# Two RWKV chunk inversions taken together in a fused pair of scans, with VectorE transposing the inverse

## The chip, the cores and the metric

One core of one Trainium2 chip runs the whole layer as one program. The metric is the device time of one execution in microseconds (us); the median of three runs is given. Only the stage in which two recurrent scans run side by side is changed.

## What is computed

The layer mixes tokens with two bidirectional recurrences over 256 context and 2048 latent tokens, then applies a mixture of experts. The changed stage is the two recurrences. Cut to its core, the reference is:

```python
def hgrn2_chunk_scan(q, k, v, logf, s0):        # 4 heads of 128, both directions
    def step(s, inp):
        bc = jnp.cumsum(ff, axis=-2)
        o_inter = jnp.einsum('nbhcd,nbhde->nbhce', qq * jnp.exp(bc), s)
        scores = jnp.einsum('nbhtd,nbhsd,nbhtsd->nbhts', qq, kk, decay)
        o = o_inter + jnp.einsum('nbhts,nbhse->nbhte', scores, vv)
        s_new = jnp.exp(blast[..., 0, :])[..., None] * s + jnp.einsum(...)
def rwkv7_scan(r, w, k, v, kk, a, s0):          # 8 heads of 64, both directions
    def step(s, inp):
        sa = jnp.einsum('nbhij,nbhj->nbhi', s, kkt)
        s = s * wt - sa * (kkt * at) + vt * kt
        return s, jnp.einsum('nbhij,nbhj->nbhi', s, rt)
```

The kernel computes the RWKV recurrence in chunks of 64 tokens. Within a chunk the state feeds back on itself, which becomes a triangular 64 x 64 system A per head. Its inverse R is grown by levels: R starts as identity plus the blocks of A next to the diagonal, and at level l = 1 to 5 the blocks of size 2^l are joined, R += R A_l R. Before level 5 all of R lies in diagonal blocks of at most 32 x 32.

## The kernel before, in words

The stage is `scans` (L1676). It has 18 turns (`HG_STEPS`); a turn is one HGRN step of 128 tokens and two RWKV steps of 64. Every engine runs its own in-order stream. `both_scans` (L1666) merges, per engine, the generator of the HGRN step (`HgrnScan`) with those of the two RWKV steps (`RwkvScan`, step 2k in the first half of the turn, 2k + 1 in the second). The generators yield places between 0 and 1, and `side_by_side` (L1256) always continues the one with the lowest place; so the order on each engine is written out at build time, and the waits between engines are semaphores. The last turns' body runs as a hardware loop over pairs of turns. d is the direction (0 forward, 1 backward), and everything is done for both.

**RWKV, one step** (order in `RW_ORDER`, L1326). `gram0` and `gram1` (L1460; L1462 without outputs) multiply the operands of a chunk into PSUM, and VectorE masks them into A and the rho, kappa products (`mask`, L1603). GpSimd cuts A into levels (`pool`, L1584), one 128 x 256 product per level and direction, six levels. `inverse` at level 0 (L1614) makes R; `turn` (L1471) multiplies R by the identity on TensorE, and ScalarE copies the transposed R out (L1539). For each level 1 to 5, `cross` (L1483) makes A_l R on TensorE, ScalarE copies it to X (L1544), and `grow` multiplies X and R twice: once for R (L1491) and, up to level 4, once for the transposed R (L1494). VectorE adds both halves (L1620; L1622 at level 5). Meanwhile the chain of the step before, n - 1, runs through the gaps: `rhs` (L1404, L1406), `solve` (L1415), `out` (L1425 to L1429), `state` (L1442, L1444) on TensorE, with ScalarE copies after the first three (L1522, L1528, L1534) and two VectorE operations on the state (L1628, L1630). The last step's chain runs after the last turn.

**HGRN, one step.** ScalarE takes the logarithm of the decays (L365), VectorE's scans sum them (L519), ScalarE makes exponentials from them (L374 to L377, after an activation table load), and GpSimd scales k and q by these (L405, L408). Then there are 16 tasks (`HG_TASKS`), two per level. A task is a VectorE difference (L494), two ScalarE exponentials (L384, L385), two GpSimd products (L418, L419), 16 score matmuls on TensorE (L437) and a VectorE copy under a mask (L502, L506, L510). At the end of the turn come `out` and `state` of HGRN (L467 to L478) and VectorE's update of its state (L531). The table `HG_GAPS` (above L1650) says at which place among the RWKV operations each of the 16 tasks stands.

**Loads.** SyncE loads a step's RWKV operands (`rw_operands`, 514 KB per direction) and tokens two steps ahead of need, as soon as the state of step n - 2 is done (`sync`, L1372 to L1378), and the HGRN operands between.

**Constants.** `masks` (L237) makes level masks of 128 columns on VectorE and copies 64-column quadrants out of them; TensorE waits for `zero_dve` (L1384), which comes after it.

## Time and profile before

| | |
|---|---|
| median of 3 runs | 4881.15 us (4879.82 to 4886.01) |
| the profiled execution, its own time | 4879.35 us |
| its span in the trace | 4877.7 us |
| TensorE busy over the span | 4263.4 us, 87% |
| VectorE, ScalarE, GpSimd busy | 2149.1, 1193.9, 1490.9 us |
| the scans' block | from 1453.2 us to about 2955 us |

The span is cut by stages that follow each other; the scans' block is the one from 1453.2 us on. Busy time of TensorE is modelled from the starts of its matmuls, which overlap each other. In the tables of waits, "issue" is idle time for which the trace shows no releaser. A line such as `64*64 64x64` says that a matmul uses a 64 x 64 corner of the array on 64 moving columns; a float32 matmul shows as two instructions.

### The profile page before, as it was taken

To read this page: it belongs to the slowest core of one execution; us is meant where nothing else is said; L and a number is where in the kernel's file an instruction comes from. 1 tells how busy PE (TensorE), PEld (TensorE's weight loads), DVE (VectorE), ACT (ScalarE), POOL (GpSimd) and SP (SyncE) were. 2 spreads that over 40 slices of the span, in tenths; PEclk is the share of its full clock that TensorE was granted. 3 is DMA by queue.
4 is the path that set the end of the run, shared out by engine and by line. 5 is a ranking of instruction groups with operands and counts; after the bars stand their busy time and mean duration, and the time that the engine had idled before them with its cause. 6 is when DMAs were issued, how large, how long until landed. Compare 5 with 4: busy or idle time off the path is not lost. (4 is left out here: it accounts for less than half of the span.)

```text
span 4877.7 us, 121761 instructions
## 1 busy us (share of the span) xinstructions
PE 4263.4 (87%) x46754; PEld 2903.1 (60%) x46754; DVE 2149.1 (44%) x3961; ACT 1193.9 (24%) x3062; POOL 1490.9 (31%) x1863
## 2 busy tenths in 40 slices
PE   2999979999987898888888885887699999998997
PEld 0777856667657888888888883444333333333333
DVE  1111146777754555555555554888311111111115
ACT  0000034444433333333343332322000000000000
POOL 0000001111113565656565563442422222221220
PEclk7999989999999999999999997988799999999999
DMA  9411145665652322232322225442776899999877
GB/s 291 176 64 55 46 150 190 201 198 195 203 160 78 96 78 89 76 98 77 98 76 80 78 76 164 137 135 88 286 301 241 358 385 388 381 391 402 336 283 293
DMA packets 320464, 914.75 MB, mean 188 GB/s; under 512 B 72336, under 2 KB 171024, under 8 KB 270640
## 3 DMA queue, kind: packets, MB, share of 16 engines
q1 hardware_dynamic: 266192, 759.98, 44.2%
q0 software_dynamic: 46944, 131.97, 7.5%
q10 hardware_dynamic: 6912, 16.78, 0.9%
q8 instruction: 319, 5.23, 0.5%
q14 instruction: 97, 0.79, 0.1%
HBM read 951.09 MB, written 209.17 MB: 238 GB/s over the span
## 5 line engine op out<-in xcount | busy, mean ns | idle before, releaser
L2525 PE MATMUL exp_gate_up<-exp_w_gate,exp_rows_and_rowsT 128*64 128x512 f32 x1664 | 741.7, 602 | 51.2 <-DMA exp_w_up<-in_moe_w_up_dram 50.1
L2525 PE MATMUL exp_gate_up<-exp_w_up,exp_rows_and_rowsT 128*64 128x512 f32 x1664 | 742.5, 603 | 0.0
L2525 PEld LDWEIGHTS exp_gate_up<-exp_w_gate,exp_rows_and_rowsT 128*64 128x64 f32 x1664 | 229.0, 139 | 536.7 <-issue 536.5
L1584 POOL TENSOR_TENSOR rw_A_level<-rw_A_rho_beta,const_level_masks 128x256 f32<-128x256 f32 x432 | 371.5, 880 | 490.4 <-DVE rw_A_rho_beta L1603 294.1
L744 PE MATMUL rwp_product<-rwp_hT,rwp_w_rw 128*128 128x256 f32 (+1 forms) x2016 | 444.7, 384 | 0.0
L744 PEld LDWEIGHTS rwp_product<-rwp_hT,rwp_w_rw 128*128 128x128 f32 (+1 forms) x2016 | 381.4, 190 | 61.5
L897 PE MATMUL hgp_product<-hgp_hT,const_w_hg 128*128 128x256 f32 x1728 | 393.7, 383 | 15.8 <-DMA hgp_hT<-s_hT 15.8
L2476 DVE TENSOR_TENSOR exp_hidden<-exp_hidden,exp_gate_up 64x512 f32<-64x512 f32 x104 | 71.9, 692 | 750.8 <-ACT exp_hidden L2457 750.8
L2550 PE MATMUL exp_down<-exp_w_down,exp_hiddenT 128*64 128x512 f32 x1664 | 380.0, 598 | 1.4
L897 PEld LDWEIGHTS hgp_product<-hgp_hT,const_w_hg 128*128 128x128 f32 x1728 | 326.5, 192 | 70.5 <-DMA hgp_hT<-s_hT 16.2
L1620 DVE TENSOR_TENSOR rw_inverse<-rw_inverse,rw_inverse_bank 128x512 f32<-128x512 f32 x288 | 197.2, 685 | 316.6 <-PE rw_inverse_bank L1494 315.4
L2457 ACT ACTIVATE exp_hidden<-exp_gate_up 64x512 f32<-64x512 f32 x104 | 61.3, 589 | 974.8 <-PE exp_gate_up L2525 974.8
L2434 POOL DMA_INDIRECT s_yb<-exp_out,exp_row_slot x104 | 103.8, 998 | 612.9 <-PE exp_rows_turned L2510 486.5
L1491 PE MATMUL rw_inverse_bank<-rw_inverse,rw_X 64*64 64x64 f32 x5760 | 236.5, 221 | 35.7 <-ACT rw_X L1544 22.4
L894 PE MATMUL hgp_product<-const_w_hg,hgp_hT 128*128 128x512 f32 x576 | 253.4, 595 | 2.0 <-DVEq L882 2.0
L2079 PE MATMUL read_projected<-read_w_out,read_mixT 128*128 128x512 f32 x512 | 237.2, 624 | 4.5 <-DVE read_w_out L1944 2.9
L1544 ACT ACTIVATE rw_X<-rw_inverse_bank 128x256 f32<-128x256 f32 x360 | 135.6, 381 | 425.2 <-PE rw_inverse_bank L1483 418.7
L1483 PE MATMUL rw_inverse_bank<-rw_inverse,rw_A_level 64*64 64x64 f32 x5760 | 216.9, 222 | 19.9 <-DVE rw_inverse L1620 11.5
L1491 PEld LDWEIGHTS rw_inverse_bank<-rw_inverse,rw_X 64*64 64x64 f32 x5760 | 200.3, 135 | 53.3 <-issue 45.0
L2550 PEld LDWEIGHTS exp_down<-exp_w_down,exp_hiddenT 128*64 128x64 f32 x1664 | 121.3, 136 | 184.9 <-issue 178.9
L2525 PEld LDWEIGHTS exp_gate_up<-exp_w_up,exp_rows_and_rowsT 128*64 128x64 f32 x1664 | 229.0, 139 | 0.0
L1494 PE MATMUL rw_inverse_bank<-rw_X,rw_inverse 64*64 64x64 f32 x4608 | 192.4, 218 | 26.2 <-issue 26.1
(401 smaller groups left out, 7711.0 us busy)
## 6 DMA issues: line engine op xcount, KB each, us to landing
exp_w_gate<-in_moe_w_gate_dram SPq DMA_DIRECT2D x208, 1024.0 KB
exp_w_up<-in_moe_w_up_dram SPq DMA_DIRECT2D x208, 1024.0 KB
exp_w_down<-in_moe_w_down_dram SPq DMA_DIRECT2D x104, 2048.0 KB
s_rw_in<-prep_operands SPq DMA_DIRECT2D x72, 514.0 KB, 4.1
rw_operands<-s_rw_in SPq DMA_DIRECT2D x72, 514.0 KB, 5.3
rw_tokens<-s_rw_tm SPq DMA_DIRECT2D x144, 192.0 KB, 6.1
hg_qkf<-s_hg_in SPq DMA_DIRECT2D x36, 768.0 KB, 7.9
mod_w<-in_w_mod_dram SPq DMA_DIRECT2D x24, 1024.0 KB, 26.1
```

Source lines behind the costliest of these rows:

```text
L744: mm = nc.tensor.matmul(mp[o % 2][0:width, 0:GROUP], w_in[:, k, c0 - 5 * D_HG:c0 - 5 * D_HG + width], hT[b][:, k, :], start=(k == 0), stop ...
L894: mm = nc.tensor.matmul(self.mp[o % 4][:], self.hT[b][:, k, j * P:(j + 1) * P], self.w[:, k, c0:c0 + D_HG], start=(k == 0), stop=(k == KD ...
L897: mm = nc.tensor.matmul(self.mp[o % 4][:, 0:GROUP], self.w[:, k, c0:c0 + P], self.hT[b][:, k, :], start=(k == 0), stop=(k == KD - 1))
L1483: i = nc.tensor.matmul(self.pa[d][q, 0, j, :], self.al[d][l % 2][q, j, :], self.rt[u][d][q, 1, j, :], start=True, stop=True)
L1491: i = nc.tensor.matmul(self.pa[d][q, 0, j, :], self.x[d][q, j, :], self.rt[u][d][q, 0, j, :], start=True, stop=True)
L1494: i = nc.tensor.matmul(self.pa[d][q, 1, j, :], self.rt[u][d][q, 0, j, :], self.x[d][q, j, :], start=True, stop=True)
L1544: nc.scalar.activation(self.x[d][:], self.pa[d][:, 0], ACT.Copy).then_inc(s["x_ready"], 1)
L1584: nc.gpsimd.tensor_tensor(self.al[d][l % 2][:], self.ar[u][d][:, :, 0, :], self.K["lvc"][:, d, l, :].unsqueeze(1).broadcast_to([P, NPAIR, ...
L1620: V.tensor_tensor(rt[:], rt[:], self.pa[d][:], ALU.add).then_inc(s["r_ready"], 1)
L2079: mm = self.nc.tensor.matmul(self.py[j][:], self.mT[:, k, :], self.w_out[:, k, j * 512:(j + 1) * 512], start=(k == 0), stop=(k == KD - 1))
L2525: i = nc.tensor.matmul(pgu[u][q:q + BLK], xT[:, k, r * BLK:(r + 1) * BLK], w[r][:, k, :], start=(k == 0), stop=(k == KD - 1))
L2550: i = nc.tensor.matmul(pd[u][c * 64 + x:c * 64 + x + BLK], hT[u][:, k, x:x + BLK], wd[r][:, k, c * 512:(c + 1) * 512], start=(k == 0), sto ...
```

## The change

A **couple** is the two RWKV steps of one turn. Their inversions run together: every level operation on GpSimd, ScalarE and VectorE is one instruction of 512 columns per direction, where there were two of 256, and `cross` and `grow` issue 32 matmul instructions per direction in a row. TensorE no longer makes the transposed R: `turn` is gone, and so is the second half of `grow` (L1494). Instead VectorE transposes R into `rT` with one instruction of 512 columns after level 0 and after each of levels 1 to 4. The chain of the state (`rhs` to `state`) for both steps of a couple runs one turn behind, steps a and b in one turn; after the last turn the chains of two steps are left. The chain has its own copy of a part of the operands (`chain_operands`, 258 KB per direction and step), loaded apart. HGRN's tasks stand in pairs: two tasks at each of eight places. `masks` builds 64-column masks directly.

```diff
-RW_ORDER = ("gram0 rhs gram1 turn cross1 solve grow1 cross2 out grow2 cross3 grow3 state cross4 grow4 cross5 grow5").split()
+RW_ORDER = ("gram0a gram0b rhs_a gram1a gram1b solve_a cross1 grow1 out_a cross2 grow2 state_a cross3 grow3 rhs_b "
+            "cross4 grow4 solve_b cross5 out_b grow5 state_b").split()
...
+    def load_rows(self, sp, m):
+        for v in range(2):
+            for d in range(2):
+                s = self.s[d]
+                wait(sp, s["grams"], 4 * m)
+                sp.dma_start(self.row[v][d][:], ...)
...
+    def load_chain(self, sp, m, v):
+        n = 2 * m + v
...
             wait(sp, s["s_ready"], n - 1)
...
-        def turn(d):
-            s = self.s[d]
-            pe.wait_ge(s["r_ready"], 6 * n + 1)
-            pe.wait_ge(s["masked"], 2 * n + 2)
-            pe.sem_inc(self.turns, 1)
-            for j, q in heads:
-                i = nc.tensor.matmul(self.pa[d][q, 1, j, :], self.rt[u][d][q, 0, j, :], K["idc"][q, :], start=True, stop=True)
-            i.then_inc(s["t_psum"], 1)
...
         def cross(d, l):
...
-            for j, q in heads:
-                i = nc.tensor.matmul(self.pa[d][q, 0, j, :], self.al[d][l % 2][q, j, :], self.rt[u][d][q, 1, j, :], start=True, stop=True)
+            for v, j, q in both_heads:
+                i = nc.tensor.matmul(self.pa[d][q, v, j, :], self.al[d][l % 2][q, v, j, :], self.rT[d][q, v, j, :], start=True, stop=True)
...
         def grow(d, l):
...
-            for j, q in heads:
-                i = nc.tensor.matmul(self.pa[d][q, 0, j, :], self.x[d][q, j, :], self.rt[u][d][q, 0, j, :], start=True, stop=True)
-            if l < 5:
-                for j, q in heads:
-                    i = nc.tensor.matmul(self.pa[d][q, 1, j, :], self.rt[u][d][q, 0, j, :], self.x[d][q, j, :], start=True, stop=True)
+            for v, j, q in both_heads:
+                i = nc.tensor.matmul(self.pa[d][q, v, j, :], self.x[d][q, v, j, :], self.r[u][d][q, v, j, :], start=True, stop=True)
...
+        def turned(d, l):
             s = self.s[d]
-            dve.wait_ge(s["s_psum"], n)
-            wait(dve, s["s_ready"], n - 1)
+            dve.wait_ge(s["grown"], 5 * m + l + 1)
+            V.transpose(flat(self.rT[d][:]), flat(self.r[u][d][:])).then_inc(s["r_ready"], 1)
...
+        at = {0: ("gram0b", 2.6), 1: ("gram1a", 2.7), 2: ("cross1", 1.2), 3: ("grow1", 1.2), 4: ("grow2", 1.2), 5: ("grow3", 1.2)}
...
+        steps = [(f"gram{k}{x}", 1.6, lambda d, k=k, v=v: mask(d, k, v)) for k in range(2) for v, x in enumerate("ab")]
+        steps += [("gram1a", 2.7, lambda d: inverse(d, 0)), ("gram1b", 2.8, lambda d: turned(d, 0))]
+        for l in range(1, 6):
+            steps.append((f"grow{l}", 1.6, lambda d, l=l: inverse(d, l)))
+            if l < 5:
+                steps.append((f"grow{l}", 1.7, lambda d, l=l: turned(d, l)))
...
+HG_GAPS = [rw_gap(x) + 0.001 * k for x in "cross1 out_a grow2 cross3 rhs_b grow4 cross5 grow5".split() for k in range(2)]
+HG_AT = ([(0.0, 0.0), (0.015, 0.01), (HG_SUM, rw_time("gram0b", 1, 1.7)), (HG_ENDS, rw_time("gram0b", 1, 1.8)), (0.09, rw_time("gram1b", 1, 0.0))]
+         + [(hg_time(t), g) for t, g in enumerate(HG_GAPS)] + [(HG_OUT, 1.0), (2.0, 2.1)])
...
         for u in range(2):
             k = 2 * g + u
-            two = itertools.chain(shifted(r(eng, 2 * k, 0), 0.0, 0.5), shifted(r(eng, 2 * k + 1, 1), 0.5, 0.5))
-            side_by_side(two, in_gaps(h(eng, k, u)))
+            side_by_side(r(eng, k, u), in_gaps(h(eng, k, u)))
```

In `masks`, the 128-column products per level and the twelve copies of quadrants into the 64-column masks go; one subtraction and one product per direction over 6 x 64 columns take their place.

## Rows read from the trace of the kernel before

**Rows 1.** Busy time by engine from the third turn's end to the last turn's (columns named)

```profile
core 0: us, PE busy (x) PEld busy (x) DVE busy (x) ACT busy (x) POOL busy (x), PEclk, DMA share, GB/s
1675.00:2946.00 1271.00, 1125.29 (x28928) 1043.12 (x28930) 692.98 (x1216) 474.47 (x1260) 756.53 (x900) 1.00 0.28 81
```

**Rows 2.** Timeline, VectorE: the HGRN state updates that end the first, third and last turn

```profile
1527.58 1.12 DVE L531 SCALAR_TENSOR_TENSOR hg_state<-hg_state,hg_decay_chunk,hg_state_psum 128x128 f32<-128x128 f32 x4 [1.31 <-PE hg_state_psum L478]
...
1674.99 1.12 DVE L531 SCALAR_TENSOR_TENSOR hg_state<-hg_state,hg_decay_chunk,hg_state_psum 128x128 f32<-128x128 f32 x4 [2.97 <-PE hg_state_psum L478]
...
2945.83 1.12 DVE L531 SCALAR_TENSOR_TENSOR hg_state<-hg_state,hg_decay_chunk,hg_state_psum 128x128 f32<-128x128 f32 x4 [3.04 <-PE hg_state_psum L478]
```

**Rows 3.** Groups by line, TensorE, in the 15 turns of rows 1

```profile
L1494 PE MATMUL rw_inverse_bank<-rw_X,rw_inverse 64*64 64x64 f32 x3840 | 160.3, 218 | 23.1 <-issue 23.1
...
L1471 PE MATMUL rw_inverse_bank<-const_ident,rw_inverse 64*64 64x64 f32 x960 | 39.1, 223 | 8.5 <-DVE rw_kappas L1603 5.6 <-issue 2.6
```

**Rows 4.** Timeline, TensorE, in one turn (start us, us, operation)

```profile
2005.84 1.09 PE L467 MATMUL hg_out_psum<-hg_v,hg_scores 64*64 64x128 f32 x16
...
2009.86 1.96 PE L1460 MATMUL rw_inverse_bank<-rw_operands 64*64 64x128 f32 x32
2011.65 0.28 PE L1404 MATMUL rw_chain_bank<-rw_state,rw_operands 64*64 64x64 f32 x4
...
2013.52 1.92 PE L1460 MATMUL rw_inverse_bank<-rw_operands 64*64 64x128 f32 x32
...
2023.07 0.69 PE L437 MATMUL hg_score_psum<-hg_qkf 128*64 128x64 f32 x16
2023.68 1.15 PE L1483 MATMUL rw_inverse_bank<-rw_inverse,rw_A_level 64*64 64x64 f32 x32
2024.66 0.28 PE L1425 MATMUL rw_chain_bank<-rw_state,rw_operands 64*64 64x64 f32 x4
...
2027.46 0.63 PE L1491 MATMUL rw_inverse_bank<-rw_inverse,rw_X 64*64 64x64 f32 x16
```

**Rows 5.** Waits of TensorE in the 15 turns (waiter, releaser: total us, times, longest)

```profile
PE rw_inverse_bank L1491 <- ACT rw_X L1544: 19.6, 13, 1.7
...
PE rw_inverse_bank L1483 <- ACT rw_inverse L1539: 2.6, 11, 0.3
```

**Rows 6.** Groups by line in the same 15 turns, GpSimd and VectorE

```profile
L419 POOL TENSOR_TENSOR hg_scaled_qk<-hg_qkf,hg_exponent 128x256 f32<-128x256 f32 x210 | 186.3, 887 | 0.0
...
L1620 DVE TENSOR_TENSOR rw_inverse<-rw_inverse,rw_inverse_bank 128x512 f32<-128x512 f32 x240 | 164.2, 684 | 256.7 <-PE rw_inverse_bank L1494 255.7
...
L1614 DVE TENSOR_TENSOR rw_inverse<-rw_A_level,const_ident 128x256 f32<-128x256 f32 x60 | 48.5, 825 | 6.6 <-POOL rw_A_level L1584 6.6
L405 POOL TENSOR_TENSOR hg_decay_to_end<-hg_qkf,hg_decay_to_end 128x512 f32<-128x512 f32 x30 | 44.9, 1498 | 14.5 <-ACT hg_decay_chunk L377 14.5
L519 DVE TENSOR_TENSOR_SCAN hg_logf_sum<-const_chunk_starts,hg_logf 128x512 f32<-128x512 f32 x30 | 41.3, 1417 | 0.3
...
L408 POOL TENSOR_TENSOR hg_decay_from_start<-hg_qkf,hg_decay_from_start 128x512 f32<-128x512 f32 x30 | 38.2, 1273 | 0.0
```

**Rows 7.** Timeline, ScalarE: table load, start of the next direction's decays, a 512-column copy

```profile
2018.39 1.28 ACT L374 ACT_TABLE_LOAD   x1
...
2021.75 0.62 ACT L374 ACTIVATE hg_decay_from_start<-hg_logf_sum 128x512 f32<-128x512 f32 x1
...
2040.00 0.60 ACT L390 ACTIVATE hg_k_tokens<-hg_state_psum 128x512 f32<-128x512 f32 x1 [0.62 <-PE hg_state_psum L452]
```

**Rows 8.** Timeline, VectorE: a memset and the first RWKV mask

```profile
1469.34 0.48 DVE L1717 MEMSET hg_state<- 128x512 f32 x1 [0.17 <-DVE const_spare L1384]
...
1470.95 0.80 DVE L1605 TENSOR_TENSOR rw_A_rho_beta<-rw_inverse_bank,const_before_upto 128x256 f32<-128x256 f32 x2
```

**Rows 9.** Groups by line, VectorE, 1440 to 1472 us: the masks

```profile
L275 DVE TENSOR_TENSOR const_level_masks<-mask_xor_float,mask_s_before_t 128x128 f32<-128x128 f32 x14 | 4.1, 292 | 0.5
```

**Rows 10.** Timeline, VectorE: the last state update of the last RWKV step

```profile
2954.22 0.42 DVE L1630 TENSOR_TENSOR rw_state<-rw_state,rw_operands 128x256 f32<-128x256 f32 x1
```

More of the change, by code:

```diff
@@ L253, in on_dve @@
         nc.vector.memset(K["eps"][:], 1e-19).then_inc(eps_ready, 1)
+        for h in range(2):
+            q = slice(h * RW_C, (h + 1) * RW_C)
+            nc.vector.tensor_copy(K["idc"][q, :], K["ident"][q, q])
+        nc.vector.memset(ge[:, 6, :], 0.0)
         dve.wait_ge(iota_done, 3)
@@ L1507, in pe @@
                 yield rw_time(name, d)
-                if name in chain:
-                    if not (isinstance(n, int) and n == 0) and (name != "out" or past_ctx):
-                        chain[name](d)
-                elif name == "turn":
-                    turn(d)
-                else:
-                    {"gram": gram, "cross": cross, "grow": grow}[name[:-1]](d, int(name[-1]))
-    def act(self, act, n, u, chain_only=False):
+                kind, v = name[:-2], "ab".find(name[-1])
@@ L1517, in act, with rhs @@
+                if kind in chain:
+                    c = 2 * m - 2 + v
+                    if with_output(m, 1) and (kind != "out" or with_output(c, RW_CTX)):
+                        chain[kind](d, v, c)
+                elif name[:-2] == "gram":
+                    gram(d, int(name[-2]), v)
+                else:
+                    {"cross": cross, "grow": grow}[name[:-1]](d, int(name[-1]))
+    def act(self, act, m, u, chain_only=False):
         nc = self.nc
-        def rhs(d):
+        def rhs(d, c):
@@ L1636, in dve @@
             return
-        steps = [("gram0", 1.6, lambda d: mask(d, 0)), ("gram0", 3.7, lambda d: inverse(d, 0)), ("gram1", 1.6, lambda d: mask(d, 1))]
-        steps += [(f"grow{l}", 1.6, lambda d, l=l: inverse(d, l)) for l in range(1, 4)]
-        if not (isinstance(n, int) and n == 0):
-            steps += [("state", 1.6, state)]
-        steps += [(f"grow{l}", 1.6, lambda d, l=l: inverse(d, l)) for l in range(4, 6)]
-        for name, later, f in steps:
-            for d in range(2):
-                yield rw_time(name, d, later)
-                f(d)
@@ L1648, in rw_gap @@
-def rw_gap(step, name):
-    return 0.5 * (step + RW_ORDER.index(name) / len(RW_ORDER))
-HG_GAPS = ([rw_gap(0, x) for x in "cross2 cross3 grow3 grow4 cross5 grow5".split()]
-           + [rw_gap(1, x) for x in "rhs turn cross1 cross2 grow2 cross3 grow3 grow4 cross5 grow5".split()])
-HG_AT = [(0.0, HG_GAPS[0] - 0.10), (0.09, HG_GAPS[0] - 0.01)] + [(hg_time(t), g) for t, g in enumerate(HG_GAPS)] + [(HG_OUT, 1.0), (2.0, 2.1)]
+        steps = [(f"gram{k}{x}", 1.6, lambda d, k=k, v=v: mask(d, k, v)) for k in range(2) for v, x in enumerate("ab")]
```

343 lines of the change are left out of this document (177 added, 166 removed).

## The prediction

> **What bounds it now.** I read first where the changed stage lies and how regular it is. The HGRN state updates that end each turn [rows 2] give the turn: from the end of the third turn (1674.99) to the end of the last (2945.83) are 15 turns, 84.7 us each; from the first turn's end to the third's are 147.4 us for two. In those 15 turns TensorE is busy 1125.3 of 1271 us at full clock, VectorE 693, ScalarE 474, GpSimd 757 [rows 1]: per turn 75.0, 46.2, 31.6 and 50.4 us. So TensorE's in-order stream sets the turn, and 9.7 us per turn it idles. The six kinds of wait that name a releaser (the longest and the shortest stand in [rows 5]; all are for X, the turned R, a mask, a sum or a load, none for the chain's copies) sum to 51.1 us, 3.4 per turn; the other 6.2 per turn is "issue", gaps of about 1 us in the middle of runs of equal matmuls, as before L1494 [rows 3]. What counts is therefore how many matmul instructions a turn has, and whether an engine beside TensorE makes it wait longer than those 3.4 us.
>
> **What an instruction costs.** The starts in [rows 4] give the pace: the rhs of both directions, 64 instructions, from 2011.65 to 2013.52, is 1.87 us, 0.029 us each. So 32 of 64 columns cost 0.93 (with a change of the operation's kind 0.98, from 2023.68 to 2024.66), 32 of gram 1.79 to 1.87 (2009.86 to 2011.65), both `out` 2.80, a task's scores 0.61, HGRN's out and state 4.02 per direction (2005.84 to 2009.86).
>
> **Removed from TensorE.** L1494 has 3840 and L1471 960 instructions in 15 turns [rows 3]: 256 + 64 = 320 per turn, 320 x 0.029 = **9.3 us per turn**, all on the engine that sets the turn. With 17% fewer of the 1929 matmuls per turn [rows 1], I let the issue gaps shrink likewise: 6.2 to 5.2.
>
> The Trainium skill ("Runtime: NRT & Kernel Launch", Instruction fetch mechanics) says that instructions come in blocks of 256 and that crossing a block is mostly hidden. If so, the gaps aren't bound to the count and stay; by that rule the time below would be 16 us higher. The trace shows gaps inside straight runs, which speaks against the rule here.
>
> **What remains of the work** is 59.9 us per turn: grams 7.4, rhs 3.7, solve 1.9, cross 9.3, grow 9.3, out 5.6, state 3.7, tasks 16 x 0.61 = 9.8, two transposes of HGRN 1.2, HGRN's out and state 8.0. The same sum with the 9.3 us is 69.2, against 75.0 busy: 5.8 us are changes between kinds and the end of the array's pipeline before each gap. Fewer changes and gaps after it: I take 3.2.
>
> **Added, beside TensorE.** VectorE: ten sums of 512 columns (0.684, L1620 [rows 6]) in place of sixteen and four of half the size, and ten transposes. The trace has no transpose. Nearest below is a 512-column memset, 0.48 us [rows 8]; nearest above the scan of the same shape, 1.42 (L519). It reads and writes one 512-column tile, so it is nearest to L1620: I take 0.7. VectorE stays near 46 us of a turn; nothing in the trace excludes that it takes longer.
>
> The Trainium skill ("VectorE: DVE Perf Modes", The three transpose paths) gives 311 ns for 128 x 128 in bf16. Taken four times for 512 columns, an estimate is 1.24 us, and the sum would rise by about 2 us per turn, 30 us in all.
>
> ScalarE copies 512 columns in 0.60 [rows 7] where it copied twice 256, and loses the four copies of the turned R. GpSimd's levels are twelve products of 512 columns at 1.27 to 1.50 (L408, L405) in place of twenty-four: no more than before. Loads: rows for a turn go out behind state_a of the turn before, some 40 us ahead; the chain's extra 258 KB pieces use queues that are 28% busy [rows 1]. I cost both at nothing; that cover would end only if a load took over 40 us. SyncE waits in the order state_a, grams, inputs used, state_b, each done in the turn before it is needed. GpSimd issues the stores of `out` between levels, as before.
>
> **New waits, by the written order.** Time runs from gram0a. gram0b waits for a mask in its bank: +0.5. VectorE then has both scans (1.4 each) before mask1a, so gram1b waits +1.3 in all. ScalarE makes the decays only after the first scan: table load 1.28, then about 1.8 per direction (2021.75 less 2018.39 is 3.36 for load, first direction and one copy [rows 7]), and the two rhs copies stand behind them: solve_a +0.7, with the table load not hidden. R at level 0 and its transpose come late on VectorE behind these: cross1 and grow1 +1.6. The largest is GpSimd. From the end of the first decays, at about 9.6, it has in a row: two products (2.8), level 1 twice (2.8), two products (2.8), task 2's (1.65, L418 and L419), level 2 twice, level 3 once (4.2), and only then task 3's 1.65: ready at 25.5. TensorE could start task 3 at 20.0: **+5**. Behind that GpSimd keeps ahead. Later: cross3 to grow3 0.1, cross4 behind the sum that VectorE makes only after task 8's scores +0.3, grow4 behind task 12's exponentials +0.3. Sum 9.8, of which I take 9.3 to show as longer turn (a gap in issue sometimes falls into a wait). The old 3.4 go.
>
> **Sum.** 59.9 + 3.2 + 5.2 + 9.3 = 77.6, say **77.5 us per turn**; 15 x 7.2 = 108 us less. The third turn has no `out` any more (its chain steps are context): 77.5 - 5.6 = 72. The second: TensorE has 35 us of RWKV and 3 of HGRN, with waits 51. Together 123 for 147.4, 24 less. The first is bound by latency: 1470.95 [rows 8] to 1527.58, 57 us for ten levels in a row; five levels of about 4.9 (cross 1.9, grow 1.9, sum and transpose not covered 1.1) and 17 for the rest make 42: 15 less. The masks: fourteen products of 0.29 (L275 [rows 9]), seven subtractions and twelve copies become two products and one subtraction of 384 columns; I estimate 6 us off the path to the first mask, if the loads are there (0 to 8). After the last turn a step's chain takes 2945.83 to 2954.22 [rows 10], 8 us, nothing beside it; a second one follows: +8.
>
> 108 + 24 + 15 + 6 - 8 = 145. The profiled execution took 4879.4, the median is 4881.15; the difference is within the three runs. 4881 - 145 = **4736 us**.
>
> **Bounds.** A turn between 73 (the head's waits mostly absorbed) and 82 (products on VectorE and GpSimd stretched, as L1614 takes 0.825 for 256 columns where L1620 takes 0.684 for 512 [rows 6]; transposes of 1.4) gives 15 x 11.7 = 176 to 15 x 2.7 = 40, with 38 from the rest: 4668 to 4803.
>
> **Rivals.**
> - *No new wait.* GpSimd and ScalarE get through the head in time, TensorE idles as before. Then a turn loses 9.3 + 1.0 = 10.3, 155 us in 15; with the 24 and 15 of the first three turns, 4 more for the same reason, 6 and -8 that is 196, 4685 us. For it: GpSimd works only 50 of 84.7 us. Against: its work isn't spread, it stands in one block after the scans. 0.19.
> - *Transposes of 1.2 to 1.8 us.* Sum and transpose of both directions stand in a row; cross3, cross4 and cross5 of direction 1 then come late. The cover is about 4.9, 3.4 and 4.0 us against 2.0 + 2T. At 1.5: 0.1 + 1.6 + 1.0 plus 1 at level 0, some 3.5 us per turn more, 4790. For it: no transpose in the trace. 0.12.
> - *Slower: VectorE's transpose takes several passes over four-byte elements.* The mechanism is the same row of waits; each further 1 us of T adds 2 us at each of levels 2, 3 and 4. The gain of 7.2 per turn is gone at T of about 2.3 to 2.5. At T = 4: 5.1 + 6.6 + 6 at the three levels and 3 at level 0, 20.7 per turn, so 98 us: 16 x 13.5 = 216 slower, 36 more in the first turns, about 5130. Against: the longest one-tile operation of this shape here takes 1.42. 0.05.
> - *The chain behind is what mattered.* If taking it off a step's path were the point, the trace should show waits of TensorE for L1522 to L1534's copies; there are none among the six kinds [rows 5]. So it gives nothing itself; that the change does what it says in its count of matmuls is in the text of the code. No chance of its own.
>
> **Chances.** Forecast 0.61; no new wait 0.19; dear transposes 0.12; slower 0.05; waits that just eat the gain (a turn of about 85 to 87, as when task 3's wait recurs at tasks 7 and 9) 0.03. About 0.2%, 10 us, is what can be told from no change: faster 0.92, same 0.03, slower 0.05. The range 4668 to 4803 holds the forecast, the second case and most of the third.
>
> **What would show it.** TensorE 320 matmuls per turn fewer; L1494 and L1471 gone; busy about 66 us per turn; the largest wait of TensorE for a releaser before a task's scores (L437) on GpSimd; waits of solve_a on ScalarE's rhs copy; a transpose on VectorE of 0.5 to 0.9 us; ten levels' chain of the first turn halved. Wrong would be: a transpose over 1.4, turns above 82, or waits on loads at gram0 or rhs.

## The result and the profile after

The changed kernel takes 4819.5 us (median; 4814.2 to 4830.7) against 4880.5 for the kernel before in the same comparison: ratio 0.9881, interval 0.986 to 0.990. It is faster by 61 us; 145 were forecast, and 4819.5 lies outside the range.

The update of HGRN's state ends each turn, as in [rows 2]. The timeline of VectorE in the changed kernel, first, third and last turn:

```profile
1512.43 1.12 DVE L525 SCALAR_TENSOR_TENSOR hg_state<-hg_state,hg_decay_chunk,hg_state_psum 128x128 f32<-128x128 f32 x4 [1.31 <-PE hg_state_psum L472]
...
1636.66 1.12 DVE L525 SCALAR_TENSOR_TENSOR hg_state<-hg_state,hg_decay_chunk,hg_state_psum 128x128 f32<-128x128 f32 x4 [2.27 <-PE hg_state_psum L472]
...
2883.21 1.12 DVE L525 SCALAR_TENSOR_TENSOR hg_state<-hg_state,hg_decay_chunk,hg_state_psum 128x128 f32<-128x128 f32 x4 [2.25 <-PE hg_state_psum L472]
```

With the first mask, now at 1466.06, and the last state update, now at 2899.72 (L1631), that gives:

| stretch | before | after | forecast of the difference | measured |
|---|---|---|---|---|
| up to the first mask | 1470.95 | 1466.06 | -6 | -4.9 |
| first turn | 56.6 | 46.4 | -15 | -10.3 |
| second and third | 147.4 | 124.2 | -24 | -23.2 |
| 15 turns | 1270.8 | 1246.6 | -108 | **-24.3** |
| chain after the last turn | 8.4 | 16.5 | +8 | +8.1 |
| stages behind | | | 0 | -5.0 |

One line misses by 84 us: a turn takes 83.1 us, not 77.5. What the 5 us of the stages behind come from I did not look into. The windows view over the 15 turns answers to [rows 1] (columns as there, the clock granted to TensorE ahead of the DMA share):

```profile
1636.66:2883.21 1246.55, 1006.63 (x24123) 942.43 (x24125) 737.62 (x1186) 441.98 (x1050) 735.32 (x720) 0.92 0.29 94
```

TensorE is busy 67.1 us a turn and idle 16.0, where it was idle 9.7 before; the clock is 0.92 where it was 1.00. TensorE's waits in the same 15 turns, against [rows 5]:

```profile
PE hg_score_psum L431 <- POOL hg_scaled_qk L413: 70.8, 19, 5.0
PE rw_inverse_bank L1490 <- issue: 37.9, 19, 3.3
PE rw_inverse_bank L1482 <- issue: 32.5, 22, 2.5
PE rw_inverse_bank L1469 <- issue: 31.1, 16, 3.3
PE rw_inverse_bank L1469 <- DVE rw_kappas L1602: 24.4, 23, 1.6
PE hg_score_psum L431 <- issue: 14.9, 7, 4.7
PE rw_chain_bank L1413 <- issue: 8.6, 12, 1.3
```

All waits with a named releaser sum to 107.9 us, 7.2 a turn; those named "issue" to 8.6 a turn (6.2 before). The first row is the one that was forecast: tasks' scores wait 4.7 us a turn for GpSimd. (In the first of the 15 turns the same wait of 4.73 us stands under "issue".)

What most stops named "issue" are, the DMA view shows, since the trace records the loading of instructions too. The queue q8 over the same 15 turns, kernel before and changed kernel (packets, MB, share):

```profile
q8 instruction: 245, 4.01, 1.4%
...
q8 instruction: 208, 3.41, 1.2%
```

Per packet TensorE runs 236 and 232 instructions (matmuls and weight loads, from the windows rows), so q8 is read as TensorE's queue. In the kernel before, 87 of the 101 stops named "issue" end 1.1 to 1.7 us after such a load has landed; in the changed kernel 69 of 87, with 98.9 of the 129.3 us. Of the waits with a named releaser only 4 of 78 and 5 of 62 do, and of moments picked at random one in ten. So most of these stops are waits for instructions. With fewer matmuls there are fewer loads, 13.9 a turn for 16.3, but the stops per load grew from 0.38 to 0.62 us; why, no run shows.

Of the groups on VectorE and GpSimd, these answer to [rows 6]:

```profile
L488 DVE TENSOR_TENSOR hg_exponent<-hg_logf_sum 128x512 f32<-128x512 f32 x210 | 210.1, 1000 | 0.0
L1623 DVE STREAM_TRANSPOSE rw_inverse_turned<-rw_inverse 128x512 f32<-128x512 f32 x150 | 106.2, 708 | 4.1
L1618 DVE TENSOR_TENSOR rw_inverse<-rw_inverse,rw_inverse_bank 128x512 f32<-128x512 f32 x150 | 101.2, 675 | 63.7 <-PE rw_inverse_bank L1490 63.7
...
L513 DVE TENSOR_TENSOR_SCAN hg_logf_sum<-const_chunk_starts,hg_logf 128x512 f32<-128x512 f32 x30 | 56.3, 1917 | 0.0
```

```profile
L1574 POOL TENSOR_TENSOR rw_A_level<-rw_A_rho_beta,const_level_masks 128x512 f32<-128x512 f32 x180 | 259.2, 1452 | 288.8 <-DVE rw_A_rho_beta L1602 284.4 <-PE rw_inverse_bank L1482 4.0
L413 POOL TENSOR_TENSOR hg_scaled_qk<-hg_qkf,hg_exponent 128x256 f32<-128x256 f32 x210 | 195.1, 929 | 0.0
...
L402 POOL TENSOR_TENSOR hg_decay_from_start<-hg_qkf,hg_decay_from_start 128x512 f32<-128x512 f32 x30 | 51.8, 1726 | 0.0
```

The transpose takes 708 ns: the unknown price was taken right (0.7), and the two rivals that rest on it fall. The scan (1417 before) and the q product (L408 before, 1273) are a third longer, where VectorE and GpSimd now both work in the head of a turn. That this is the cause isn't shown: in e9 below the q product stands late in the turn and takes 1341 ns, but the scan stays at 1926.

Two places show what became of the time. First, task 3's wait, in the timeline of TensorE and in windows around it:

```profile
2162.21 1.12 PE L431 MATMUL hg_score_psum<-hg_scaled_qk 128*64 128x64 f32 x16 [4.77 <-POOL hg_scaled_qk L413]
```

```profile
2158.00:2162.00 4.00, 0.00 (x0) 0.00 (x0) 3.30 (x6) 0.00 (x0) 4.00 (x4) 0.96 0.00 0
...
2164.00:2168.00 4.00, 4.00 (x71) 3.69 (x71) 0.65 (x1) 0.73 (x2) 2.94 (x4) 0.50 0.01 4
2168.00:2172.00 4.00, 4.00 (x128) 3.93 (x126) 0.10 (x1) 2.52 (x8) 1.57 (x3) 0.93 0.00 0
```

After the idle stretch, TensorE runs about 6 us at a granted clock of 0.50, the lower of its two levels (1.2 GHz), and issues 71 matmuls in 4 us where it issues 128 behind it. The wait of 4.8 us costs some 2.6 us more when it is over (an estimate: 5.8 us of work at 71/128 of the pace).

Such stretches stand behind each wait of 4 to 5 us for GpSimd, behind each back edge (below) and behind some of the shorter stops. Cut into slices of 1 us, the 15 turns have 10.5 us a turn of busy time at 0.50, where the kernel before has 0.4. At 71/128 of the pace that is, as an estimate, 4.7 us lost a turn.

Second, the head of a turn. The turns before were nearly alike (82 to 86 us from the fourth on, but for one of 89); now every second one from the seventh on, the one that starts at the loop's back edge (the expectations count from zero and call these even), takes 87 to 90 us and the others 79 to 83 (the last 74). The loop has seven rounds of two turns, so six back edges are taken. The timeline at such a place:

```profile
2217.68 0.65 PE L1469 MATMUL rw_inverse_bank<-rw_operands 64*64 64x128 f32 x8 [2.29 <-issue]
2220.67 5.58 PE L1469 MATMUL rw_inverse_bank<-rw_operands 64*64 64x128 f32 x48 [2.34 <-issue]
```

```profile
2221.00:2224.00 3.00, 3.00 (x30) 2.69 (x28) 1.16 (x2) 0.00 (x0) 0.00 (x0) 0.50 0.01 3
```

Two stops, and the clock is 0.50 behind them, at all six back edges. The kernel before has one stop of 2.3 to 3.0 us there, and its clock stays at 1.00 behind four of the six and falls for 3 to 4 us behind two:

```profile
1926.74 1.96 PE L1460 MATMUL rw_inverse_bank<-rw_operands 64*64 64x128 f32 x32 [2.63 <-issue]
```

### The profile page after: what moved, and what is told of

The parts are those of the page before. It is cut to its first block and busy times, and to the rows that moved or that the text cites. A ratio compares the mean times of both kernels' runs of the same rounds, so it can differ in the third digit from the quotient of the medians.

```text
span 4818.2 us, 108835 instructions
## 1 busy us (share of the span) xinstructions
PE 4110.1 (85%) x40994; PEld 2775.7 (58%) x40994; DVE 2192.6 (46%) x3896; ACT 1153.3 (24%) x2810; POOL 1466.2 (30%) x1647
## 5 line engine op out<-in xcount | busy, mean ns | idle before, releaser
L1574 POOL TENSOR_TENSOR rw_A_level<-rw_A_rho_beta,const_level_masks 128x512 f32<-128x512 f32 x216 | 310.2, 1449 | 360.2 <-DVE rw_A_rho_beta L1602 311.6
L2467 ACT ACTIVATE exp_hidden<-exp_gate_up 64x512 f32<-64x512 f32 x104 | 61.2, 588 | 970.0 <-PE exp_gate_up L2535 970.0
L1482 PE MATMUL rw_inverse_bank<-rw_inverse_turned,rw_A_level 64*64 64x64 f32 x5760 | 202.2, 224 | 53.7 <-issue 41.7
L1490 PE MATMUL rw_inverse_bank<-rw_inverse,rw_X 64*64 64x64 f32 x5760 | 204.2, 226 | 42.0 <-issue 41.9
L412 POOL TENSOR_TENSOR hg_scaled_qk<-hg_qkf,hg_exponent 128x256 f32<-128x256 f32 x224 | 185.8, 829 | 137.0 <-ACT hg_exponent L379 135.2
L1482 PEld LDWEIGHTS rw_inverse_bank<-rw_inverse_turned,rw_A_level 64*64 64x64 f32 x5760 | 188.2, 139 | 62.5 <-issue 59.8
L488 DVE TENSOR_TENSOR hg_exponent<-hg_logf_sum 128x512 f32<-128x512 f32 x224 | 222.9, 995 | 0.0
L1490 PEld LDWEIGHTS rw_inverse_bank<-rw_inverse,rw_X 64*64 64x64 f32 x5760 | 190.4, 140 | 50.2 <-issue 47.7
```

Source lines behind the costliest of these rows:

```text
L412: nc.gpsimd.tensor_tensor(zk, level_views(k, d, l)[1], dk, ALU.mult)
L488: nc.vector.tensor_tensor(v, bv, ref.broadcast_to(bv.shape), ALU.subtract).then_inc(s["diff_ready"], 1)
L1482: i = nc.tensor.matmul(self.pa[d][q, v, j, :], self.al[d][l % 2][q, v, j, :], self.rT[d][q, v, j, :], start=True, stop=True)
L1490: i = nc.tensor.matmul(self.pa[d][q, v, j, :], self.x[d][q, v, j, :], self.r[u][d][q, v, j, :], start=True, stop=True)
L1574: nc.gpsimd.tensor_tensor(flat(self.al[d][l % 2][:]), self.ar[u][d][:].rearrange("p v j x t -> p (v j) x t")[:, :, 0, :], self.K["lvc"][:, ...
```

## Experiments

All ratios are to the kernel before, on the same chip. On the chips used it takes 4865.6 to 4880.6 us, so gains below are differences of ratios in us of 4880 (good to some 13 to 19 us), and a forecast total is compared with the ratio times 4880.5. "Turn" is the mean of the 15 turns in the profiled execution. Unless said otherwise a run starts from the changed kernel, whose ratio is 0.9881 and whose turn is 83.1.

| run | median us | ratio, interval | turn us | clock |
|---|---|---|---|---|
| e1 two mask levels later | 4792.4 | 0.9814 [0.9781, 0.9847] | 81.1 | 0.94 |
| e2 wait filled, 128-wide weights | 4886.9 | 1.0008 [0.9989, 1.0027] | 87.5 | 0.96 |
| e3 rows' loads first | 4785.8 | 0.9804 [0.9773, 0.9834] | 80.6 | 0.93 |
| e4 32 instructions as padding | 4820.6 | 0.9881 [0.9851, 0.9912] | 82.6 | 0.93 |
| e5 before + VectorE's transposes only | 4865.6 | 0.9959 [0.9942, 0.9976] | 82.8 | 0.96 |
| e6 tasks single | 4794.7 | 0.9823 [0.9803, 0.9843] | 80.9 | 0.95 |
| e7 wait filled, small | 4786.9 | 0.9802 [0.9784, 0.9821] | 80.9 | 0.95 |
| e8 three moves | 4710.4 | 0.9645 [0.9626, 0.9664] | 76.4 | 0.95 |
| e9 q products later | 4750.8 | 0.9743 [0.9718, 0.9769] | 78.6 | 0.94 |
| e10 rows first, levels spread | 4698.6 | 0.9638 [0.9612, 0.9665] | 75.1 | 0.96 |
| e11 three moves, tasks single | 4705.8 | 0.9644 [0.9618, 0.9670] | 77.0 | 0.95 |
| e12 levels spread | 4722.7 | 0.9694 [0.9676, 0.9713] | 77.5 | 0.96 |
| e13 TensorE's loop written out | 4797.3 | 0.9861 [0.9838, 0.9884] | 81.8 | 0.92 |
| e14 before, the same | 4845.2 | 0.9958 [0.9940, 0.9977] | 82.5 | 0.99 |
| e15 e10, the same | 4705.7 | 0.9660 [0.9639, 0.9680] | 76.3 | 0.96 |
| e16 all four loops written out | 4743.3 | 0.9734 [0.9717, 0.9751] | 78.0 | 0.93 |
| e17 e10, the same | **4647.1** | **0.9533** [0.9517, 0.9549] | 72.4 | 0.97 |
| e18 before, the same | 4819.8 | 0.9898 [0.9874, 0.9921] | 81.6 | 0.99 |

### Is removing TensorE's matmuls worth its price? (e5)

```diff
-                    i = nc.tensor.matmul(self.pa[d][q, 1, j, :], self.rt[u][d][q, 0, j, :], self.x[d][q, j, :], start=True, stop=True)
+            V.transpose(flat(self.rt[u][d][:, 1]), flat(self.rt[u][d][:, 0])).then_inc(s["r_ready"], 1)
```

> The kernel before with one part of the change alone: VectorE turns R (a 128x512 transpose a level and direction), and TensorE's matmuls for it (L1471, L1494 of before) go; steps stay apart, masks, tasks and the state's chain stay as they were. Theory A, that the columns taken from TensorE are worth their price wherever they lie: 9.3 us a turn less, a turn of 75.4 and a total of about 4710. Theory B, that TensorE's idle time grows by most of what its work shrinks, because a level's chain (product, sum, turn, product) is as long as before: named waits of TensorE rise from 3.4 to over 8 us a turn, a turn of 80 to 84, a total of 4790 to 4865.

Theory B by the turn and the total. (The run's transposes are 128x256, one a step, level and direction, at 0.445 us; the expectation says 128x512.) The windows view of the 15 turns, and the longest two of TensorE's waits:

```profile
1688.08:2929.37 1241.29, 1034.89 (x24123) 943.87 (x24125) 749.26 (x1516) 457.15 (x1200) 758.30 (x900) 0.96 0.28 82
```

```profile
PE rw_inverse_bank L1481 <- ACT rw_X L1526: 43.3, 30, 2.9
PE rw_inverse_bank L1473 <- DVE rw_inverse L1604: 34.3, 76, 1.1
```

The same 4800 matmuls are gone, yet a turn is 2.0 us shorter, not 9.3. Busy time falls by 6.0 a turn only, at a clock of 0.96; in slices of 1 us, 6.7 us a turn are busy at 0.50, which is an estimate of 3.0 lost. Idle time rises by 4.1: named waits go from 3.4 to 7.0 a turn (theory B had over 8), above all those for X and for the turned R shown here and 16.6 us for GpSimd's levels, which weren't there before. The matmuls that went had covered a level's chain.

### Does the clock take part? (e2, e7)

e7 puts work without a use ahead of task 3's wait; e2 was the first try, with weights of 128 columns.

```diff
+                if t == 3:
+                    wait(pe, s["combined"], 16 * m + t - 2 + 1)
+                    for i in range(56):
+                        h = HALF[i % 2]
+                        nc.tensor.matmul(self.spare_psum[1][h, i % HH, :], self.K["ident"][:, h], self.K["ident"][:, 0:RW_C], start=True, stop=True)
```

> The changed kernel, with 48 extra matmuls (96 instructions, about 3.6 us) on TensorE ahead of task 3's scores, into unused columns of PSUM; the output is unchanged. They fall into the wait of 4.8 us for GpSimd. Theory A (the wait drops the clock, and the half clock costs time): clock at full after task 3, 2.5 to 3.5 us per turn less in spite of more work, 35 to 50 us in all. Rival B (the clock does not depend on the wait, or the half clock costs nothing because other engines set the pace there): 0 to 15 us more than the changed kernel, by the extra instructions' loading.

```diff
+                    for i in range(48):
+                        nc.tensor.matmul(self.spare_psum[1][:, i % HH, :], self.K["ident"][:], self.K["ident"][:, 0:RW_C], start=True, stop=True)
```

e2's 96 instructions took 10.9 us, 6 longer than the wait they should fill, so its time settles nothing. Behind them the clock stayed at 1.00 (2097 to 2125 us), and without them TensorE's busy time is 64.8 us a turn for 67.1.

> The changed kernel with 56 products of 64 columns more (weights of 64 columns, in a spare half of a PSUM bank, 2 to 4 us of work) ahead of TensorE's wait of task 3. They do nothing for the output. Theory A, that part of the loss of the 15 turns is the clock of 0.5 in the 6 us behind a wait of 5 us: the filled wait costs nothing itself, the slice behind it shows a clock near 1.00, and a turn is 2 to 3 us shorter, 4775 to 4790. Theory B, that the clock falls because of what GpSimd and VectorE or the loads do and not for the idle time: no change, 4815 to 4825, with the clock behind the wait at 0.5 still.

Theory A: e7's 112 instructions take 3.4 us, and adding them makes the kernel 0.8% **faster**, 2.2 us a turn. Without them TensorE's busy time is 65.0 us a turn for 67.1, which is nearly all of the gain. Timeline and windows of e7 at task 3:

```profile
2063.37 3.44 PE L442 MATMUL hg_score_psum<-const_ident 128*64 128x64 f32 x112
2067.63 0.69 PE L432 MATMUL hg_score_psum<-hg_scaled_qk 128*64 128x64 f32 x16 [0.82 <-POOL hg_scaled_qk L414]
```

```profile
2063.00:2067.00 4.00, 3.81 (x128) 3.67 (x126) 3.19 (x6) 0.00 (x0) 4.00 (x5) 1.00 0.01 4
2067.00:2071.00 4.00, 3.37 (x94) 3.17 (x96) 2.24 (x3) 0.42 (x2) 4.00 (x4) 1.00 0.02 4
2071.00:2075.00 4.00, 4.00 (x129) 3.87 (x125) 0.48 (x2) 3.19 (x8) 3.77 (x6) 1.00 0.01 4
```

The Trainium skill ("TensorE: Matmul & The Clock Gate", Part 1: The HAM clock gate) says that the clock follows how busy the engine has been, with 1.2 GHz after idleness. The rows agree: 0.50 behind an idle wait, 1.00 behind the same wait filled.

### GpSimd's order in the head (e1, e12, e9, e6)

The edit of e1, and behind it the one of e12:

```diff
+        at = {0: ("gram0b", 2.6), 1: ("gram1a", 2.7), 2: ("out_a", 0.2), 3: ("grow2", 0.1), 4: ("grow2", 1.2), 5: ("grow3", 1.2)}
```

```diff
-        at = {0: ("gram0b", 2.6), 1: ("gram1a", 2.7), 2: ("cross1", 1.2), 3: ("grow1", 1.2), 4: ("grow2", 1.2), 5: ("grow3", 1.2)}
+        at = {0: ("gram0b", 2.6), 1: ("gram1a", 2.7), 2: ("out_a", 0.2), 3: ("grow2", 0.1), 4: ("grow3", 0.1), 5: ("grow4", 0.2)}
-        for v, name in ((0, "grow2"), (1, "state_b")):
+        for v, name in ((0, "grow3"), (1, "state_b")):
```

> The changed kernel, with GpSimd's levels 2 and 3 put behind the products of tasks 3 and 5 in its order; nothing is left out. In the changed kernel TensorE waits 4.7 us per turn for task 3's products, and the granted clock falls to half for about 6 us after it. Theory A (the wait and the clock it costs are the missing gain): the wait falls to about 1 us, the clock stays at full there, a turn gets 3.7 + 3 = 6 to 7 us shorter, some 90 to 105 us in 15 turns. Rival B (the clock falls for another reason, such as the lower share of matmuls in a turn): 3.7 us per turn, 55 us in all, and the half clock stays at about as many us per turn. Rival C (another engine is as late as GpSimd): under 20 us.

The wait at task 3 fell to 0.65 us in most turns, but task 7 then waited 2 to 3.5 us for GpSimd, which worked without a pause for 30 us (2130.95 to 2161.48). By its ratio e1 gains 33 us, less than theories A and B said and more than C. The late engine is GpSimd still, at another place.

> The changed kernel with GpSimd's mask levels 2 to 5 spread over the whole head, and the loads as they were. With the rows' loads first as well it gained 121 us; the rows' loads alone gained 34, two of the levels moved (2 and 3) 27. If the spread is the larger part: 4730 to 4750. If it is the two together: 4770 to 4795.

The spread is the larger part: 91 us by the ratio, 4731, the lower end of the first forecast. (A store of `out` also moved one place, as the edit shows.) The waits of TensorE in e12:

```profile
PE rw_inverse_bank L1482 <- issue: 38.2, 26, 2.7
PE rw_inverse_bank L1469 <- issue: 32.3, 16, 3.6
PE hg_score_psum L431 <- POOL hg_scaled_qk L413: 26.2, 33, 1.7
```

GpSimd's wait fell from 70.8 to 26.2 us and from 5.0 to 1.7 at the longest, while its work stayed the same (735 us). Of the 5.6 us a turn that this saves, 3.0 are that wait, and 1.7 are TensorE's busy time (67.1 to 65.4), at a clock of 0.96 for 0.92.

> The changed kernel with GpSimd's products of q with the decays (a 128x512 product a turn and direction, 3.5 us a turn) moved behind its products of tasks 12 and 13, and nothing else. The run with three moves together gained 110 us, 49 more than the two single ones sum to. Theory A, that GpSimd in the first half of a turn is what holds the changed kernel: this alone shortens a turn by 2 to 4 us (the wait of L431 at task 3 falls from 4.7 to about 1.5 us, the clock behind it stays up), total 4760 to 4790. Theory B, that the three only gain together: within 10 us of the changed kernel, 4810 to 4830.

```diff
+            if t in (12, 13):
+                wait(pool, s["out_done"], 2 * (m - 1) + d + 1)
+                nc.gpsimd.tensor_tensor(self.eb[d][:], self.qkf[u][d][:, 0], self.eb[d][:], ALU.mult).then_inc(s["q_scaled"], 1)
```

Taking 3.5 us of other work out of GpSimd's head gives the same kind of gain, 4.5 us a turn, a little more than theory A said; the wait for GpSimd falls from 70.8 to 30.1 us.

> The changed kernel with HGRN's sixteen tasks at sixteen single places instead of eight pairs. Theory A, that GpSimd is full in the first half of a turn and the wait at task 3 comes from that: task 3 then stands two places later than out_a less one, the wait of L431 for L413 falls from 4.7 us a turn to under 3, the clock behind it stays up, a turn 1 to 2.5 us shorter, 4780 to 4805. Theory B, that pairs are needed as cover for the chain of the steps: waits for masks, sums and turns grow by more than 3 us a turn, a turn of 84 to 86, 4835 to 4865.

```diff
-HG_GAPS = [rw_gap(x) + 0.001 * k for x in "cross1 out_a grow2 cross3 rhs_b grow4 cross5 grow5".split() for k in range(2)]
+HG_GAPS = [rw_gap(x) for x in "cross1 grow1 out_a cross2 grow2 state_a cross3 grow3 rhs_b cross4 grow4 solve_b cross5 out_b grow5 state_b".split()]
```

The wait for GpSimd halves, to 32.6 us, and the time is theory A's. But waits for X (20.7 us) appear and those for turned inverses grow (5.5 to 16.7), as theory B said, so all named waits together fall by 6 us only. What is gained, 33 us over the 15 turns, stands in the stops named "issue" (129.3 to 93.7), less 9 us of longer busy time. So e6 doesn't show that the wait for GpSimd was its gain.

### The order of the loads (e3, e8, e10, e11)

```diff
+                        r.load_rows(sp, k)
                         if with_output(k, 1):
                             r.load_chain(sp, k - 1, 0)
-                        r.load_rows(sp, k)
```

> The changed kernel, with SyncE's loads of the next turn's rows ahead of the chain's loads, so that 2 MB of the 5 MB that go out in one burst after state_a go out some 25 us sooner. Theory A (a burst that fills the DMA engines delays the loading of instructions, which goes the same way): TensorE's issue gaps fall from 8.8 us per turn by 1 to 2, 15 to 30 us in all. Rival B (the gaps are set by the count of instructions and their places alone): no difference beyond 5 us, gaps still 8.8 per turn.

38 us gained by the ratio, more than either said. Behind the middle of a turn the stops named "issue" fell from 73.9 to 51.5 us over the 15 turns, and the waits of the scores (L431), under either name, from 85.7 to 68.6. In all, the stops named "issue" fell by 2 us only, since 12 us of the waits of the scores have moved to that name in e3. In the changed kernel the later stops stand in the stretch where the loads move up to 398 GB/s (2191 to 2196 us). But a load of instructions takes as long in both (1.11 and 1.06 us), so why an earlier load of the rows shortens the stops isn't shown.

The next run joins e3's and e12's edits with e9's, and the one behind it leaves e9's out.

> The changed kernel with the rows' loads ahead of the chain's, GpSimd's mask levels spread over the whole head, and GpSimd's products of q with the decays behind task 13. If GpSimd's order and the loads' are two separate losses (27 us and 34 us in the runs with each alone), the sum holds: about 4755, a turn near 78.8. If both act through the same stops of TensorE, less: 4775 to 4785. If the later q products make the next turn's outputs wait: above 4790.

> The run with three moves less the move of the q products: rows' loads first and mask levels spread. Single gains of 27 and 34 us would sum to 4759 if they are independent; if the q products are the part that turns these into 110 us, this run stays at 4750 to 4770; if levels spread over the whole head (instead of two of them moved) are, it comes to 4715 to 4735.

e8 lies below all three of its forecasts, and e10 has the same ratio within the intervals: with the levels spread, the q products may stay where they are. e10 gave more than any of its forecasts too. The sums behind both took the gain of two levels moved, 33 us by the ratio, where all of them spread were worth 91.

> The run with three moves, with HGRN's tasks at sixteen single places too. Singles gained 25 us on the changed kernel, by halving the wait for GpSimd at task 3. Theory A, that this gain was that wait alone: it is gone already in the run with three moves (0.4 us a turn), so nothing is gained, 4705 to 4735, and waits for X (ACT L1536) and turned inverses come in place. Theory B, that pairs cost something of their own (bursts for ScalarE, issue stops): 4680 to 4695.

Theory A by the time: single tasks gain nothing on e8. Its reason isn't shown. Against e8 the stops named "issue" fall from 124.1 to 84.3 us as in e6, but now named waits (43.0 to 61.2) and busy time (976.8 to 1007.1) rise by as much and more.

### The back edge (e4, e13 to e18)

```diff
+                for _ in range(32):
+                    pe.sem_inc(r.turns, 1)
                 both_scans(pe, h.pe, r.pe)
```

> The changed kernel, with 32 semaphore increments on TensorE ahead of the first turn, which only move the loop's code by 32 instructions. In the changed kernel TensorE stops twice at the loop's back edge, 2.2 to 3.3 us and, 8 matmuls later, 1.9 to 2.3 us more, and the clock falls to half for 6 us; the kernel before stops once, 2.3 to 2.7 us. Theory A (the second stop is a code block's boundary just behind the loop's start): one stop is left, the clock stays up, 4 to 6 us less in every second turn, 30 to 45 us in all. Rival B (the second stop comes from the loads or from a wait): no difference beyond 5 us, both stops stay.

e4 puts 32 semaphore instructions ahead of TensorE's scans. The second stop at the back edge went, as its theory A said, but named waits and stops elsewhere took its place (named waits 7.2 to 8.9 us a turn), and the time is the same.

```diff
+    if straight:
+        for g in range(HG_STEPS // 2):
+            turn(g)
+        return
     peel(eng, HG_STEPS // 2, turn)
```

> The changed kernel with TensorE's loop of seven rounds written out, so that its program has no back edge; the other engines keep theirs. Theory A, that the two stops at the back edge and the clock behind them make every second turn some 8 us longer: even turns fall from 88 to about 80 us, 7 times 8, total 4755 to 4775, and the stops of 2.3 and 3.3 us at the head of a turn are gone. Theory B, that new code stops TensorE as well wherever it comes to it: stops without a named releaser stay at 8 to 9 us a turn or grow, total 4810 to 4840.

> The kernel before with TensorE's loop written out in the same way, as a control. Its turns hardly alternate, so by theory A its one stop of 2.3 to 2.7 us at every second turn is all that can go: 7 times 2.5, total 4855 to 4865. By theory B (straight code stops as often): 4870 to 4890.

> The fastest kernel so far (rows' loads first, mask levels spread, 4699 us) with TensorE's loop written out. Its even turns are 80.5 us and the others 71.6: by theory A these come to 73 or so, 7 times 7.5, total 4640 to 4660; by theory B 4690 to 4720.

With TensorE's loop alone written out, the long turns stay at 86 to 87 us: theory A's forecast failed in e13 and e15. By their ratios they are at 4813 and 4715, in theory B's ranges, and neither is clearly apart from the same kernel with its loop (10 us below, 11 above). The control e14 gains 20 us, 4860, as theory A said. The timeline of e13 at that place says why the long turns stay:

```profile
2209.73 1.29 DVE L1602 TENSOR_TENSOR rw_A_rho_beta<-rw_inverse_bank,const_before_upto 128x512 f32<-128x512 f32 x2 [5.74 <-issue]
2210.52 3.44 PE L1469 MATMUL rw_inverse_bank<-rw_operands 64*64 64x128 f32 x32 [6.03 <-issue]
```

VectorE stands 5.7 us at its own back edge before it masks the first grams, and TensorE waits for the bank. (Instruction loads on a second queue, q14, land at 2206.02 and 2208.38, in VectorE's stop; such loads close together come at the back edges only.) Two stops lay side by side; removing one bares the other.

> The changed kernel with the loop of both scans written out on TensorE, VectorE, ScalarE and GpSimd (with TensorE's alone the time fell by 22 us and VectorE stood 5.74 us at its own back edge, with TensorE waiting 6.03 us behind it). Theory A, the back edges of the engines one beside the other hold the head of every second turn: both stops go, even turns come down from 88 to 80 or 81, total 4755 to 4775. Theory B, new code makes VectorE and TensorE stop just as long at that place: even turns still 86 or more, 4790 to 4810.

> The fastest kernel so far (rows' loads first, mask levels spread) with all four loops written out. Theory A: its even turns (80.5 us) come down to 73 or 74, total 4640 to 4665. Theory B: 4690 to 4710.

> The kernel before with all four loops written out, the control. By theory A its back edge is one stop of 2.3 to 3.3 us on both engines in every second turn, so 4840 to 4855 (TensorE's alone gave 4845): little more than with TensorE's alone. If it falls much below 4840, the changed kernel has lost nothing more at its back edge than the kernel before.

With all four loops written out theory A holds: all 15 turns of e16 are 74 to 80 us, with no alternation, and the total by its ratio is 4751, just below theory A's range. e17 (4653) is inside it. The windows row of e16, and its grams at the start of a turn where the changed kernel had its two stops:

```profile
1630.99:2801.61 1170.62, 987.50 (x24122) 927.25 (x24124) 738.13 (x1185) 443.17 (x1050) 742.15 (x720) 0.93 0.31 100
```

```profile
2175.51 1.96 PE L1469 MATMUL rw_inverse_bank<-rw_operands 64*64 64x128 f32 x32
2177.79 1.42 PE L1469 MATMUL rw_inverse_bank<-rw_operands 64*64 64x128 f32 x22 [0.32 <-issue]
```

e16's ratio is 0.0147 below the changed kernel's, 72 us, and e18's is 0.0102 below one, 50 us. So most of the back edge's cost stood in the kernel before already, unseen, as its turns did not alternate; the changed kernel loses about 22 us more there, and by the intervals that difference may be anything from about 4 to 40. e18's forecast (4840 to 4855) was missed: 4831 by its ratio. Its last sentence would read a time much below 4840 as no extra loss at all in the changed kernel, and an extra loss near 4 us isn't excluded. SyncE kept its loop, and which of the other three loops matters beside TensorE's wasn't separated.

The Trainium skill ("Runtime: NRT & Kernel Launch", Instruction fetch mechanics) says that a taken branch out of the fetched window stalls the engine for a fetch. The stops at the back edge agree with it: on TensorE the first is 2.2 to 3.3 us in either kernel, the second in the changed one 1.9 to 2.3, and in the changed kernel each ends 1.2 to 2.0 us after an instruction load has landed on q8.

e17 has both remedies, 51 us less than e10 by the ratios. Its ratio is 0.9533: 224 us less than the kernel before on its chip, against 61 for the change alone.

## Why the prediction was wrong

The direction held, and so did the work taken off TensorE and the largest new wait. Two other terms of the sum failed. The forecast turn was 63.1 (work and transitions) + 5.2 (issue) + 9.3 (new waits); measured are 67.1, 8.6 and 7.2.

- **"TensorE is busy 1125.3 of 1271 us at full clock."** What was built on this failed most, by 4.0 us a turn: "59.9 + 3.2" carries durations from a trace with clock 1.00 to a kernel in which TensorE idles longer. There the clock falls to 0.50 behind long waits, and a wait for GpSimd costs its length and some 2.6 us after it. e7 shows this by adding work, and the busy time at 0.50 is enough for the whole 4.0 (4.7 by the estimate above). In e17, at 0.97, busy time is 63.3 a turn (950.07 / 15), so the sum of the work itself was about right. The prediction isn't of one mind here: its signs say "busy about 66 us per turn", 2.9 more than its sum. With 66 the same sum gives 80.4 us a turn.
- **"I let the issue gaps shrink likewise."** Wrong in sign: 6.2 became 8.6, not 5.2, 3.4 us a turn off. The loads of instructions did shrink with the count of matmuls (16.3 to 13.9 a turn), the stops per load grew. Some stand at the loop's back edge, on TensorE and VectorE at once (e13, e16), some in the second half and fall with an earlier load of the rows (e3). The Trainium skill's sentence that I weighed, that crossing a block is mostly hidden, would have left them at 6.2, also too low. "The trace shows gaps inside straight runs, which speaks against the rule here" was a misreading: those gaps are where the loads land. In the changed kernel two loads of three leave no stop, and the third costs 6.6 us a turn. The sentence of the same section on branches bore on this kernel too, and I did not weigh it. The trace of before had shown its case, too: not all its gaps are of about 1 us, since six before L1460 are 2.3 to 3.0, one at each back edge.
- **"TensorE could start task 3 at 20.0: +5".** Right: 4.8 us at task 3, 4.7 a turn. All new waits were put at 9.3 and are 7.2; the rest of the difference is mainly solve_a's wait (0.7 forecast, 1.6 us in all 15 turns) and that before cross1 and grow1 (1.6 forecast, 0.4 measured). What I did not see is that this wait depended on the written order alone: spread over the turn, the same GpSimd work saves 5.6 us a turn (e12).
- **"320 x 0.029 = 9.3 us per turn."** The count and the price are right as work. As a gain the term was too simple: alone (e5) it brings 2.0 us a turn and 20 us in all, since these matmuls had covered a level's chain and kept the clock up. In the full change the joint inversion, which gives TensorE two steps' work per wait, stands beside it; their shares of the 15 turns weren't separated.
- **The transpose** at 0.7: 0.708, right. The Trainium skill ("VectorE: DVE Perf Modes", The three transpose paths) led to an estimate of 1.24, which the measurement refutes for this shape. VectorE as a whole is at 49.2 us a turn, not "near 46".
- **First turn** -15: -10.3. The clock over that turn is 0.75 where it was 0.93, so the clock may have taken part again; no run separates it. **Second and third** -24: -23.2. **Masks** -6: -4.9. **Chain at the end** +8: +8.1.
- **The rivals.** "No new wait" (4685) fell by the 7.2 us of waits. Its premise could nearly be had by order alone: in e10 named waits are 3.8 a turn (3.4 in the kernel before) and a turn is 75.1, where the rival has 74.4. "Turns above 82" was named as what would prove the forecast wrong, and 83.1 did. The range's bound of 82 had room for stretched products, but none for a slower clock.

What stays open: why stops per instruction load grew, and why an earlier load of the rows shortens them; where the stops named "issue" without such a load come from; and the shares of joint inversion and chain in the 15 turns.

## What to carry to other kernels

If an edit takes work from the engine that sets the time, count what that work covered: its idle time can grow. Here TensorE's clock was halved for some 6 us behind each wait of about 5 us, so price such idle time above its length. When a helper engine idles for 40% of a turn and is still late, look at where its work stands in the written order before making it less. Stops of several engines at a loop's back edge lay side by side here, so test them by writing out all the loops, not one. Before a stop is called unexplained, look in the DMA records for an instruction load that lands just before it ends.

## What was not expected of the hardware

- 112 useless matmul instructions (3.4 us a turn) made the kernel 0.8% faster, by keeping the granted clock at 1.00 behind the wait that they fill.
- A hardware loop's back edge stopped TensorE for 2.2 to 3.3 us, and VectorE for 5.7 us in e13. Loops of seven rounds on four engines, written out, gave 50 us before and 72 after, about 8 and 12 us for each of the six back edges (with whatever else differs between a loop and straight code).
- Most stops of TensorE named "issue" end 1.1 to 1.7 us after a 16 KB load of instructions has landed (87 of 101 in the kernel before, 69 of 87 after).
- Names of waits are not stable: in e16 the wait of L431 for GpSimd appears as "issue" (77.7 us for 70.8 with its releaser named), at the same place of the turn and mostly of the same length, 4.7 us. Compare places, not labels.
- One 128 x 512 float32 transpose on VectorE takes 0.708 us, hardly more than a sum of that shape (0.675); one of 128 x 256 takes 0.445 (e5).
